# A hybrid decoder layer on eight cores: the query projections of the attention heads move to the keys stage

**Trace summary.** The page is one execution under the profiler, slowest core; times in us unless marked ns, Lnnn a source line. Parts: engine busy times, 40 slices in busy tenths (PEclk is TensorE's granted clock), DMA queues, the critical chain, the costliest instruction groups (busy, mean ns, idle before and its releaser), DMA issues. The chain is left out here.

```text
span 1114.0 us, 11372 instructions; the slowest of 8 cores (1082.1 to 1114.0 us)
## 1 busy us (share of the span) xinstructions
PE 840.1 (75%) x4134; PEld 596.2 (54%) x4134; DVE 620.1 (56%) x1275; ACT 244.7 (22%) x555; POOL 254.8 (23%) x229
## 2 busy tenths in 40 slices
PE   3896989988899999999999999964354433334444
PEld 2684677777788878788888638941011110001111
DVE  6854256662343213455555436666768686786556
ACT  4475153552231222111111101110101010110000
POOL 1000022112332130000000001752343443434300
PEclk9886778999799997999999979996676876666668
DMA  9816544641713236655555599999999999999995
GB/s 298 269 39 196 123 99 141 148 114 41 247 63 141 40 131 231 227 189 189 189 190 189 189 326 348 339 304 337 346 344 328 338 342 333 336 346 332 330 348 183
DMA packets 56056, 257.51 MB, mean 231 GB/s; under 512 B 14368, under 2 KB 18752, under 8 KB 27200
## 3 DMA queue, kind: packets, MB, share of 16 engines
q0 software_dynamic: 18432, 134.23, 35.4%
q1 hardware_dynamic: 29264, 112.33, 30.6%
q10 hardware_dynamic: 8304, 10.23, 4.0%
HBM read 247.31 MB, written 9.45 MB: 230 GB/s over the span
## 5 line engine op out<-in xcount | busy, mean ns | idle before, releaser
L2164 PE MATMUL bank<-w_raw,mixes 128*64 128x512 f32 x168 | 105.5, 774 | 135.7 <-ACT mixes L2209 99.8
L353 PE MATMUL bank<-act_hi,w_hi 128*128 128x512 f32 x384 | 164.4, 428 | 4.3 <-PEq L190 4.3
L353 PE MATMUL bank<-act_lo,w_hi 128*128 128x512 f32 x384 | 162.6, 423 | 0.0
L353 PE MATMUL bank<-act_hi,w_lo 128*128 128x512 f32 x384 | 159.9, 416 | 0.0
L2164 PEld LDWEIGHTS bank<-w_raw,mixes 128*64 128x64 f32 x168 | 26.6, 175 | 211.5 <-ACT mixes L2209 110.8
L379 PEld LDWEIGHTS bank<-act_own,w_raw 128*128 128x128 f32 x768 | 112.5, 206 | 15.8 <-issue 6.6
L379 PE MATMUL bank<-act_own,w_raw 128*128 128x64 f32 (+1 forms) x768 | 112.9, 283 | 2.6 <-PEq L190 1.5
L353 PEld LDWEIGHTS bank<-act_hi,w_hi 128*128 128x128 f32 x384 | 76.8, 200 | 18.5 <-issue 6.7
L2361 POOL DMA_INDIRECT w_raw<-in_peer_v,expert x42 | 58.4, 1392 | 118.7 <-PE bank L2164 67.4
L353 PEld LDWEIGHTS bank<-act_hi,w_lo 128*128 128x128 f32 x384 | 76.6, 200 | 13.0 <-issue 0.2
L353 PEld LDWEIGHTS bank<-act_lo,w_hi 128*128 128x128 f32 x384 | 76.8, 200 | 12.0
(11 more groups left out here) (352 smaller groups left out, 1460.7 us busy)
## 6 DMA issues: line engine op xcount, KB each, us to landing
w_raw<-in_w_values SPq DMA_DIRECT2D x24, 1024.0 KB, 7.6
w_raw<-in_w_att SPq DMA_DIRECT2D x16, 1024.0 KB, 8.4
w_raw<-in_w_out SPq DMA_DIRECT2D x14, 1024.0 KB, 6.0
w_raw<-in_w_mem_kv SPq DMA_DIRECT2D x8, 1024.0 KB, 11.9
w_raw<-in_w_keys SPq DMA_DIRECT2D x8, 1024.0 KB, 11.3
w_raw<-in_peer_wq SPq DMA_DIRECT2D x6, 1024.0 KB, 34.9
act_lo_raw<-in_peer_wq SPq DMA_DIRECT2D x4, 1024.0 KB, 27.8
act_hi_raw<-in_peer_wq SPq DMA_DIRECT2D x4, 1024.0 KB, 34.5
```

The source lines that it names most:

```text
L353: mm = pe.matmul(out, w, x, start=(m == 0), stop=(m == SPLIT_MM - 1))
L2164: mm = pe.matmul(bank[0:OWN, 4 + d, :], mixes[:, e % RING, :], cols(V_PLACES[e % V_SLOTS][0], d), start=False, stop=(e == STEPS - 1))
```

**Starting point.**

- median of 3 runs: 1110.91 us
- profiled execution, its own time: 1115.7 us
- its span (slowest core, core 1): 1114.0 us
- spans of the 8 cores: 1082.1 to 1114.0 us
- mean granted TensorE clock, core 1: 0.852 of full speed

**Task.**

```python
h = layer_norm(x, ln_emb_w, ln_emb_b)                     # x: 512 x 2048, float32
proj = h @ w_in                                           # 2048 -> 4*1024 + 16 + 3*512 + 512
gdn_qkv, gdn_z, gdn_a, gdn_b, sb_qkv, mem_q = split(proj) # 8 delta heads, 4 stick-breaking, 4 memory heads
# stick-breaking head (4 of them, 128 wide), strictly causal:
z = q_sb @ k_sb.T * 128 ** -0.5
log_not = where(causal, -softplus(z), 0)
after = reversed cumulative sum of log_not, without itself
o_sb = where(causal, exp(log_sigmoid(z) + after), 0) @ v_sb
# memory head (4 of them): keys and values from layer_norm(mem) @ w_mem_kv, 256 tokens
o_mem = softmax(mem_q @ mk.T * 128 ** -0.5) @ mv
# delta heads: keys k = l2_normalize(silu(causal_conv(k))), per 128-token block
#   lower = (beta k) k^T * decay, inverted, then a scan over blocks
h = layer_norm(ALPHA * h + concat(o_gdn, o_sb, o_mem) @ w_out)
# then PEER: top-16 experts of each of 8 heads, rows of peer_u and peer_v gathered
out = layer_norm(ALPHA * h + peer_ffn(h))
```

**Patch.**

1. The queries of all eight stick-breaking and memory heads are computed in `delta_keys`. The weights are laid out anew: a unit now holds two 128-row blocks of w_in for all 1024 query columns. The own tokens (64) are the loaded operand and 512 weight columns move; the stick-breaking half of the columns goes to partitions 0 to 63 of bank 6, the memory half to partitions 64 to 127. The sums run over the eight units; ScalarE then scales and copies them, TensorE turns them, VectorE copies them out. One unit is used per delta head. The eight units are loaded between the key units instead of between the attention units; the number of bytes stays.
2. `embed`: x is turned between memory units 4, 5 and 6 instead of 5, 6 and 7.
3. `embed`: the gate weights are loaded at the end of this stage into a row of x that is no longer needed.
4. `attention`: the two maskings run on VectorE instead of GpSimd. TensorE turns sv after a quarter of SK instead of after SQ.

```diff
@@ unit order
-U_SQ, U_MQ, U_SK, U_SV = range(4)
+U_SK, U_SV = range(2)
+U_SM = 5
-UNITS_MEM, UNITS_KEYS, UNITS_ATT, UNITS_Q = 2 * MH, GH, 4 * SH, 2 * PH
+UNITS_MEM, UNITS_KEYS, UNITS_ATT, UNITS_Q = 2 * MH, 2 * GH, 2 * SH, 2 * PH
+KEY_UNITS = [(U_K, 0), (U_K, 1)]
+for _h in range(GH):
+    KEY_UNITS += [(U_SM, _h)] + [(U_K, _h + 2)] * (_h + 2 < GH)
@@ embed, sync
             sp.wait_ge(s_turned, KD)
+            sp.dma_start(core.gate_weights(), dram["w_gates"]).then_inc(core.s_gates, 16)
@@ embed, tensor
-            for c in range(1, 5):
+            for c in range(1, 4):
                 project(c)
...
-            for c in (5, 6):
-                for k in range(4 * (c - 5), 4 * (c - 4)):
+            for c in (4, 5, 6):
+                for k in range(4 * (c - 4), 4 * (c - 3)):
                     turn(k)
                 project(c)
-            for k in range(8, 12):
+            for k in range(12, KD):
                 turn(k)
             project(7, (0, KQ // 2))
             turn_memory_keys()
-            for k in range(12, KD):
-                turn(k)
             project(7, (KQ // 2, KQ))
@@ embed, vector
-            for c in (4, 5, 6):
+            core.split_lo(dve, 4)
+            for i, c in enumerate((5, 6, 7, FIRST)):
                 core.split_lo(dve, c)
-            x_low(range(0, 4))
-            core.split_lo(dve, 7)
-            x_low(range(4, 8))
-            core.split_lo(dve, FIRST)
-            x_low(range(8, KD))
+                x_low(range(4 * i, 4 * (i + 1)))
@@ delta_keys, sync
-            sp.dma_start(wg[:, :, :], dram["w_gates"]).then_inc(s_w_in, 16)
...
-                if ATT0 + h < ATT0 + RAW:
-                    core.load_unit(sp, ATT0 + h)
+                if h < LOADING:
+                    core.load_unit(sp, KEY0 + RAW + 2 * h + 2)
                 sp.wait_ge(s_kend, h + 1)
                 sp.dma_start(dram["key_ends"][h], k_end).then_inc(s_end_stored, 16)
+                if h < LOADING:
+                    core.load_unit(sp, KEY0 + RAW + 2 * h + 3)
@@ delta_keys, tensor
+            def queries_of(n):
+                c = KEY_AT[U_SM, n]
+                core.wait_loaded(pe, c)
+                for i in range(2):
+                    k = 2 * n + i
+                    for half in range(2):
+                        w = core.slot(c)[:, (2 * i + half) * COLS:(2 * i + half + 1) * COLS]
+                        mm = pe.matmul(QUERIES_PS[half * OWN:(half + 1) * OWN, :], core.act_own[:, k, PAD:PAD + OWN], w,
+                                       start=(k == 0), stop=(k == KD - 1))
+                mm.then_inc(core.s_plain_used, 1)
...
                 project(h + 1, (FIRST_KK, FIRST_TURN))
+                if h == 0:
+                    queries_of(0)
                 turn_keys(h)
                 project(h + 1, (FIRST_TURN, FIRST_BETA))
+                if h + 1 < GH:
+                    queries_of(h + 1)
+                else:
+                    turn_queries()
                 turn_betas(h)
                 project(h + 1, (FIRST_BETA, SPLIT_MM))
             products(GH - 1)
-            pe.wait_ge(s_copied, GH)
-            core.project_plain(pe, bank[:, 0, 0:OWN], SQ0, core.act_own[:, :, PAD:PAD + OWN])
@@ delta_keys, scalar (the copy of exp_run moves behind the tanh)
+                if h == GH - 1:
+                    core.wait_used(act, KEY_AT[U_SM, GH - 1])
+                    act.activation(queries[:, :], QUERIES_PS, ACT.Copy, scale=SCALE).then_inc(s_queries, 1)
@@ attention, tensor
                 if s == 0:
                     turn_own()
-                    pe.wait_ge(s_kept, DB // 2)
                 else:
-                    pe.wait_ge(s_sq, s)
-                    core.project_plain(pe, SQ_PS, unit(s, U_SQ), own)
+                    pe.wait_ge(s_sk, s)
+                    core.project_split(pe, SK_PS, unit(s, U_SK), core.act_hi, core.act_lo, (0, SPLIT_MM // 4))
                     turn_values(s - 1)
-                    pe.wait_ge(s_exps, s)
-                core.project_plain(pe, MQ_PS, unit(s, U_MQ), own)
-                if s:
-                    pe.wait_ge(s_sk, s)
-                    core.project_split(pe, SK_PS, unit(s, U_SK), core.act_hi, core.act_lo, (0, SPLIT_MM // 2))
+                    core.project_split(pe, SK_PS, unit(s, U_SK), core.act_hi, core.act_lo, (SPLIT_MM // 4, SPLIT_MM // 2))
                     outputs(s - 1)
@@ attention, vector (the same two lines leave gpsimd)
+                dve.tensor_tensor(soft[:, LAST, :], soft[:, LAST, :], before[:, :], ALU.mult).then_inc(s_masked, 1)
...
+                dve.tensor_tensor(z[:, LAST, :], z[:, LAST, :], not_before[:, :], ALU.add).then_inc(s_arg_masked, 1)
```

More of the change, by code:

```diff
@@ L96 @@
 KEY0 = UNITS_MEM
+KEY_UNITS = [(U_K, 0), (U_K, 1)]
+for _h in range(GH):
+    KEY_UNITS += [(U_SM, _h)] + [(U_K, _h + 2)] * (_h + 2 < GH)
+assert len(KEY_UNITS) == UNITS_KEYS
+KEY_AT = {unit: KEY0 + i for i, unit in enumerate(KEY_UNITS)}
 ATT0 = KEY0 + UNITS_KEYS
@@ L100 @@
 VALUE_AT = {unit: VAL0 + i for i, unit in enumerate(VALUE_UNITS)}
-IS_SPLIT = [True] * (UNITS_MEM + UNITS_KEYS) + [u in (U_SK, U_SV) for _ in range(SH) for u in range(4)]
+IS_SPLIT = [True] * UNITS_MEM + [u == U_K for u, _ in KEY_UNITS] + [True] * UNITS_ATT
 IS_SPLIT += [u == U_V for u, _ in VALUE_UNITS] + [False] * UNITS_Q
@@ L238, in __init__ @@
         self.s_split_used, self.s_plain_used = sem("w_split_used"), sem("w_plain_used")
+        self.s_gates = sem("gate_weights_loaded")
         self.s_ln1, self.s_out, self.s_keys = sem("ln1_params_loaded"), sem("out_written"), sem("peer_keys_loaded")
@@ L269, in open_low, with gate_weights @@
         self.low = ctx.enter_context(self.nc.sbuf_tensor("low", [P, T], F32))
+        self.queries_t = ctx.enter_context(self.nc.sbuf_tensor("queries_t", [P, SH, 2, OWN], F32))
     def check_memory(self):
         assert self.nc.sbuf_base <= MEMORY_AT, self.nc.sbuf_base
+    def gate_weights(self):
+        return self.h1[:, 0:KD * 2 * GH].rearrange("p (k n) -> p k n", k=KD)
     def slot(self, c):
@@ L285, in source @@
         if c < ATT0:
-            return self.dram["w_keys"][c - KEY0]
+            u, n = KEY_UNITS[c - KEY0]
+            return self.dram["w_keys" if u == U_K else "w_queries"][n]
         if c < VAL0:
@@ L640, in _ @@
                 mem_parts(k)
-            for c in range(3, 7):
+            for c in range(3, 5):
                 core.split_hi(act, c)
[L643 to L647, removed]
+            for c in (5, 6, 7):
+                core.split_hi(act, c)
+                for k in range(4 * (c - 5), 4 * (c - 4)):
+                    x_parts(k)
             for n in range(MB):
@@ L650, in _ @@
             core.split_hi(act, FIRST)
-            for k in range(8, KD):
+            for k in range(12, KD):
                 x_parts(k)
@@ L736, in sem @@
             return phase_semaphore(nc, ctx, "keys_" + name)
-        wg, wg_parts = sb("wg", [P, KD, 2 * GH]), sb("wg_parts", [P, KD, 2, 2 * GH], F32R)
+        wg, wg_parts = core.gate_weights(), sb("wg_parts", [P, KD, 2, 2 * GH], F32R)
         dt_bias, a_log = sb("dt_bias", [P, GH]), sb("a_log", [P, GH])
@@ L747, in delta_keys @@
         col = sb("col", [P, 2, TB])
+        queries = sb("queries", [P, SH * P])
         ab_t, run_rows = k_beta[0:4 * GH, :], k_end[0:TB * GH, 0:P]
         s_params, s_chain, s_pads = sem("params_loaded"), sem("dve_chain"), sem("pads_zeroed")
-        s_g_in, s_w_in, s_g_split, s_g_proj, s_g_ab, s_g_turned, s_g_dve, s_g_act, s_g_sums = (
-            sem("gates_" + n) for n in ("in", "weights_in", "split", "projected", "copied", "turned", "dve", "act", "sums"))
+        s_g_in, s_g_split, s_g_proj, s_g_ab, s_g_turned, s_g_dve, s_g_act, s_g_sums = (
+            sem("gates_" + n) for n in ("in", "split", "projected", "copied", "turned", "dve", "act", "sums"))
         s_run_rows, s_run_kept, s_log_run = sem("run_rows"), sem("run_rows_kept"), sem("log_runs_loaded")
@@ L758, in delta_keys @@
         s_exp_run, s_diff, s_exp, s_masked, s_le = (sem(n) for n in ("run_exp", "log_decay", "decay_exp", "decay_masked", "decay_le"))
+        s_queries, s_queries_turned, s_queries_t = (sem("queries_" + n) for n in ("copied", "turned", "t_copied"))
         s_kb, s_kend, s_kbt_mm, s_kbt, s_kk, s_low = (sem(n) for n in ("beta_rows", "end_rows", "beta_turned", "beta_copied", "kk_ready", "low_ready"))
@@ L764, in delta_keys @@
         FIRST_KK, FIRST_TURN, FIRST_BETA = 9, 27, 46
+        LOADING = GH - 2
         in_own = slice(FIRST_OWN, T)
-        SK0, SQ0, SV0 = ATT0 + U_SK, ATT0 + U_SQ, ATT0 + U_SV
+        SK0, SV0 = ATT0 + U_SK, ATT0 + U_SV
+        QUERIES_PS, QUERIES_T_PS = bank[:, GATES_BANK, :], bank[:, 5, :]
         TURNED_PS, BETA_PS, KK_PS = bank[:, 2, :], bank[:, 3, :], bank[:, 4, :]
@@ L771, in unit @@
         def unit(h):
-            return KEY0 + h
+            return KEY_AT[U_K, h]
         def after(h):
@@ L878, in products, with turn_queries @@
                 mm.then_inc(s_kk, 1)
```

(56 more changed lines are left out.)

12 lines of the change are left out of this document (2 added, 10 removed).

**After the run.** The edit saved 3.0% of the run time.

The changed kernel takes 1078.12 us, the median of 4 runs (1072.12 to 1082.74); the kernel before took 1112.11 us (1106.14 to 1113.71, 4 runs). The ratio is 0.970, with a 95% interval of 0.964 to 0.976: 34 us, or 3.0%, faster. The forecast was 1088 us in a range of 1074 to 1102.

A forecast was written before the change was run, and what follows sets the result against it. TensorE was taken to set the pace until the last phase's gathers; 30 + 4 + 5 + 2 - 8 - 5.5 = 27 us gained, taken as 23 for clock and returning waits: 1088 us, range 1074 to 1102.

The forecast's parts named there:

- The price of what was removed: Eight SQ and MQ units of 16 narrow matmuls, 3.7 us each on TensorE, go: 30 us gained.
- The price of what was added: Keys stage: a query unit of four 512-column products costs about 2 us, eight 16 us, 18 at the lower clock.
- The filling of idle time: Keys stage: new units fill 10 of 12 us of TensorE idle time before turns, so net cost is 8 us.
- The clock: Gain cut from 27 to 23 us, as a denser TensorE may get a lower clock and some waits return.
- The wait for sv: Attention: TensorE's idle 4.1 us before the first turn of sv, hung on GpSimd's masking behind a split, should go.
- Gates and first stage: The gates' 5.2 us wait for weights should go; turning x sooner shortens the first barrier's wait by perhaps 2 us.
- What was given back: 5.5 us lost: about 2.5 us open at the barrier behind keys, 3 us more waiting for GpSimd's first SV split.

**Why the prediction was right, and where its steps missed.**

The main cause of the 34 us: seven narrow query units, with the weights as the loaded operand and 64 columns moving, left the attention stage, where TensorE was busy for 147.8 of 152.3 us, and the keys stage took their work, in a form that costs 1.94 us a unit and not 3.7, almost wholly into idle time. Attention is 28 us shorter on the median core (152.3 to 124.2), the keys stage 1.9 us longer (144.2 to 146.1). With the old form in the keys stage that stage took 153.5 us. Attention is 124 us long in each kernel tried with the units gone and the loads on time, whatever else was put back: 124.3 with the old form in the keys stage, 124.0 with the maskings on GpSimd, 123.8 with the first stage as before.

- **The price of what was removed: right, slightly small.** Eight units at 3.7 us made 30 us. On most cores the seven of the attention stage took 29.5 us and the eighth, in the keys stage, 3.68: one of the seven ran for 7.09 us, in a stretch with a granted clock of 0.50 of full speed. Those 3.4 us more were not won: the changed kernel has such a stretch too, under other matmuls, and TensorE's busy time in attention fell by 25.3 us (147.96 to 122.66, core 6), about what seven units cost at full clock (7 x 3.7 = 26, an estimate).
- **The price of what was added: right.** A query unit is now four products of 512 columns with the 64 own tokens loaded, and the two halves of the columns go to different halves of the partitions. The forecast took 2 us a unit from the turning of the own rows, whose products also alternate between the two halves of the columns. A unit took 1.94 us. With both halves put on the same side it took 3.65 us, and in the old form 3.68. So swapping the operands alone gains nothing here; that neighbours run side by side does. The Trainium skill, TensorEngine Tiling (Array Packing), says under "Key Properties" that different tiles of the array can load weights and multiply in parallel; the 1.94 against 3.65 us agrees.
- **The filling of idle time: right in kind, cautious in size.** The keys stage was to grow by 8 us for the new units, less 1 us at its end. It grew by 1.9 us on the median core and by 1.5 on the fastest ones (141.8 to 143.3). In two further kernels with the same keys stage (one with only the maskings moved back, one with other loads behind attention) the fastest cores took 141.5 and 141.4 us, no more than before. TensorE's busy time in it rose from 129.8 to 137.5 us and its idle time fell from 14.4 to 8.6: the wait before the first keys (1.9 to 4.1 us) went and that for the beta rows was halved, from 10.0 to 5.1 us by the medians. The change also moved a copy of ScalarE behind the tanh in this stage; no run tells how much of the shorter wait is due to that.
- **What the keys stage still pays: not in the sum.** ScalarE waited there for 256 KB reads of the decay rows (`keys_log_run`), 2.2 to 9.2 us before and 9.8 to 18.3 us after the change, now that 12 loads of 1 MB start in this stage and not 7 (DMA share 0.42 before, 0.58 after, core 6). Behind such a wait the beta rows come late (3.6 us at a time on the slowest core). Over the changed kernel and the two others with the same keys stage, the cores on which this wait was 5 us or less took 141.4 to 142.7 us for the stage, and those with 14 us or more 146.7 to 151.4 us. No run moved these reads, so this is what the traces suggest and not what a run showed.
- **The clock: the step that failed.** 4 us were taken off because a denser TensorE may be granted a lower clock and some waits return. Waits did return, behind attention (below), but the clock did not fall. The granted clock of the keys stage was 0.97 of full speed before (median) and 0.99 after, and in attention 0.96 in both. On the slowest core of either profile the clock of attention fell to 0.50 (1.2 GHz) once, and each time TensorE stood idle just before: before the change, on core 1, it was 0.50 from 288 to 301 us, around and behind the 4.1 us wait for sv, and 1.00 from there to 340 us with TensorE busy for 38.9 of 39 us; after it, on core 7, it was 0.50 from 245.5 to 255 us, behind the 3.1 us at the barrier, and 1.00 from 256 to 300 us with TensorE busy for 43.9 of 44 us. The low clock of the keys stage on the two slowest cores of before (0.86, 154 us where other cores took 142 to 146) was not the price of a denser TensorE: the changed kernel with the maskings and two loads moved back had it on two cores too (0.88, 155 us), while four others of its cores did the same work in 141 us at 1.00.
- **The wait for sv: right in size on the profiled core, half of the cause.** The 4.1 us were put down to GpSimd, whose masking stood behind a split. That was the end of the chain. At its head ScalarE waited 9.7 us for the load of SK of the next head, and so the split itself was late. With the maskings back on GpSimd, and the loads on time, the wait does not return. With SK and SV of the next head loaded behind the small block transfers as well, ScalarE waits 6.4 to 11.2 us for SK, TensorE idles before the products of SK, and attention grows from 124.0 to 129.8 us. So loading that unit in the keys stage was enough to end the wait, and the move of the maskings added nothing to it. Whether that move alone would have been enough was not run; by the times in the trace of before it would have ended the wait on core 1 (ScalarE free at 284.7 us, TensorE at 286.7) and left about 2 of 7.1 us on core 5, an estimate.
- **Gates and first stage: 5 and 2 us forecast, 5.4 and 4.1 measured.** With both put back the two stretches took 10.1 and 91.8 us instead of 5.3 and 88.3, and the kernel 1083.7 us. The term for the earlier turns was too small by half.
- **What was given back: right where it was named, with one wait missing.** The idle time at the barrier behind the keys stage went from 1.0 to 3.1 us (2.5 more was forecast), and the first SV waited 1.7 to 2.6 us for its low part (3 forecast). Not seen was the border behind attention. VectorE's wait there for head 0's keys and ends grew from 8.8 to 12.3 us by the medians, and TensorE, which had not idled before the projection Z on five of the eight cores, did so for 2.9 to 8.0 us on all. With the 1 MB weight units at this border loaded earlier or held back, VectorE waited 5.9 to 7.5 us and the stage took 262.5 us instead of 269.7, so those loads do slow the reads. But they stood at the border before the change too, and why the wait grew stays open.

Put together by the medians of one execution each: 4.1 + 5.4 + 28.2 - 1.9 us is 36 us by the end of attention (37.4 when the medians are taken at that point itself), then 2.8 us lost behind the border and 5.2 in the last stage, 29.5 us at the end. The forecast held that a gain on TensorE moves the end almost one to one; that is so up to the end of attention, and 8 of the 37.4 us are lost behind it. The forecast's sum before the clock was taken off was 27 us: some 2 us too few for the first stage, 5 too few in the keys stage, 1 too few in attention, and 8 lost behind it that it lacked. That 27 lies so near 29.5 is luck, as two errors of 8 us cancel. The 34 us measured compare the slowest cores, and in the profiled execution of before the slowest one was a core with the low clock in the keys stage. Of the 5.2 us in the last stage the cause stays open: it took 437.6 us in that execution, 432.4 before, and 430.1 to 435.5 in the six other kernels, which are the same there; no run singled it out.

**What to carry to other kernels.**

Before pricing work that moves between stages, write down TensorE's idle time in the stage it goes to, by wait: small matmuls that need nothing of the running head, put just before a turn that waits, cost only what exceeds the wait. Follow a wait back beyond the engine that released it; here the last releaser was a masking behind a split, and the first a DMA queued too late, and with the DMA on time the masking cost nothing. At the border of a stage, and inside one that takes in more weight loads, look for small reads that the work waits for and that run beside 1 MB loads.

**What the runs showed of the hardware.**

- Products of 64 loaded columns into different halves of the partitions ran side by side: 8 recorded passes of 512 columns in 1.94 us when they alternated, 3.65 us when all went to the same half. (The second half of the columns then lay in another bank; no run changed the bank alone.)
- 16 float32 matmuls of 64 moving columns with 128 x 128 weights loaded for each took 3.68 us, as much as 4 of 512 moving columns with 64 loaded. The first moves 1024 columns in all, the second 2048, so the narrow form is not paid by its columns; that it is paid by its 16 loads is likely, but was not run.
- A VectorE operation between two operands in SBUF lasted as long as GpSimd's big subtraction beside it. In the kernel before, on core 1, the first line is VectorE's (the same operation took 0.38 us on core 2), the second GpSimd's. The Trainium skill, SBUF — State Buffer, says in "Who interferes with whom" that a VectorE instruction with two SBUF inputs contends with a GpSimd instruction that reads SBUF; the trace agrees.

```profile
285.02 4.58 DVE L1386 TENSOR_TENSOR spread<-blocks 128x210 f32<-128x210 f32 x1
```

```profile
284.87 4.50 POOL L330 TENSOR_TENSOR w_lo<-w_raw,w_hi 128x2048 fp32r<-128x2048 f32 x1 [12.27 <-ACT w_hi L324]
```

- Cores of one execution differ in the granted clock of a stage: the keys stage of before took 154 us at 0.86 on cores 0 and 1 and 141.8 us at 0.99 on cores 2 and 4, with the same instructions. From 160 to 200 us core 1 was granted 0.81, core 2 1.00.
